# GpSimd takes two tiles of each quarter of scale1 and shift1 in place of TensorE

## The chip, the core and the metric

The kernel runs on one core of a Trainium2 chip. Its engines are TensorE (PE, matrix products into PSUM), VectorE (DVE), ScalarE (ACT) and GpSimd (POOL), each with its own instruction stream, and SyncE (SP), whose queue issues nearly all DMA transfers from HBM to SBUF. Streams wait for each other through semaphores. The metric is the device time of one execution in microseconds.

## What is computed

The reference is one decoder layer in float32 on 256 tokens of width 2048. What matters here is its start: a conditioning vector `c` gives shift and scale of the first normalization, and every projection needs the modulated input.

```python
c_act = jax.nn.silu(c)
mod = c_act @ w_ada[l] + b_ada[l]
shift1, scale1, gate1, shift2, scale2, gate2 = jnp.split(mod, 6, axis=-1)
h = modulate(rms_norm(x, norm1_gain[l]), shift1, scale1)     # h * (1 + scale) + shift
proj = h @ w_in[l]
aq, ak, av, gq, gk, gv, gr, glr, ga, gb = jnp.split(proj, offsets, axis=-1)
# attention, gated linear attention, their merge, output projection, ConvFFN follow
```

`shift1` and `scale1` are a vector of 2048 times a matrix of 2048 x 4096, 33.5 MB of weights that are used once.

## The kernel before

All weights stream from HBM in pieces of 512 KB. A **unit** is one piece, 256 rows by 512 columns: `load` (L361) brings it into one of four slots of `stage`, ScalarE rounds it to `w_hi` (`hi`, L596), DVE subtracts to get `w_lo` (`lo`, L924), and PE multiplies with both (`token_unit`, L1420; `unit`, L1437), in the first units with twelve matmuls of 512 columns. A slot is loaded again when `lo` has passed it (`lo_done`), and rounded again when PE has used it (`used`).

`scale1` and `shift1` come in eight **quarters** of 512 columns, first four of `scale1`, then four of `shift1`. A quarter is eight **parts** of 512 KB (two row tiles of 128 x 512) in the buffer `early`, one slot for each part. Each row tile is to be weighted with one column of `cact` and summed. DVE does that for most parts (`columns`, L968): one instruction per row tile, `tensor_scalar` for the first and `scalar_tensor_tensor` for the others, which add to `colacc`. PE does it for the parts in `PE_PARTS` (L65; two in the quarters up to 4, one in 5 to 7), with four one-column matmuls per row tile (`reduce_early`, L1480). Then PE adds up `colacc` over the partitions with four more (`sum_early`, L1495) into PSUM bank `b4`, and DVE takes the quarter from there (`take_scale`, L983; `take_shift`, L989). ScalarE forms the next four column tiles of the modulated input from it, and DVE their low half (`low_half`, L994).

The order of everything is written out by hand and each engine keeps it. DVE's order is L1005 to L1053: in turn `n` of the loop at L1017 it mixes the parts of quarter `n` with the subtractions of six units, `lo(6q - 5)` to `lo(6q)`, and ends with the taking-over. PE's is L1565 to L1594: after unit 6q - 2 of the running count it calls `reduce_early(q)`, for q from 1 to 7. SP's is L425 to L436: six units and eight parts for each quarter, in a fixed mix; an `early` slot is loaded again when the part of the quarter before has been used (L382 to L387: `col_done` for DVE's parts, `col_pe` for PE's), and a `stage` slot waits for `lo_done` of the unit four before. A wait in SP's stream holds up all loads behind it. GpSimd sets constants at the start (L540 to L551) and then waits for the attention bias (L554).

Of the kernel before, what the change touches and what calls it, by code (L numbers as in the profile page):

```python
# [14 lines left out]
P = 128  # L15
# [46 lines left out]


EARLY = 8
PE_PARTS = ((0, 1), (6, 7), (6, 7), (6, 7), (6, 7), (7,), (7,), (7,))  # L65
DVE_PARTS = tuple(tuple(p for p in range(EARLY) if p not in mine) for mine in PE_PARTS)
COLS_BEFORE = tuple(2 * sum(len(p) for p in DVE_PARTS[:q]) for q in range(9))


# [77 lines left out]
def layer(nc, x, c, rel, w_ada, b_ada, g1, w_in, qg, kg, sinks, wgk, bgk, ggla, wba, wbg, wo, g2,  # L147
# [17 lines left out]
    def sb(name, at, shape, dt=F32):  # L165
        return nc.alloc_sbuf_tensor_at(name, shape, dt, offset=base + int(at * KB))
# [32 lines left out]
    vt = sb("vt", 116, [P, 2, 2 * P])  # L199
    sq = sb("sq", 118, [P, NT, T])  # L200
    rstd = sb("rstd", 122, [P, NT, T])
    p1 = sb("p1", 118, [P, NT, 2 * P])
    p0 = sb("p0", 122, [P, NT, P])
    pt = sb("pt", 124, [P, 3, NB])
# [91 lines left out]
    with ExitStack() as ctx:  # L296
        def sem(name):
            return ctx.enter_context(nc.semaphore(name))
# [16 lines left out]
        xsq_done, n1_rstd, xs_dve, xs_act = sem("xsq_done"), sem("n1_rstd"), sem("xs_dve"), sem("xs_act")  # L315
        x_tr, xnT_ready = sem("x_tr"), sem("xnT_ready")
        early_full = [sem(f"early_full{i}") for i in range(EARLY)]
        col_done, col_pe, col_sum, col_taken = sem("col_done"), sem("col_pe"), sem("col_sum"), sem("col_taken")
        xahi_done, xa_ready = sem("xahi_done"), sem("xa_ready")
        ga_out, ga_saved, ga_in = sem("ga_out"), sem("ga_saved"), sem("ga_in")  # L320
        diag_ready, ga_row, ga_added, siga_done = sem("diag_ready"), sem("ga_row"), sem("ga_added"), sem("siga_done")
# [38 lines left out]
        def _(sp):  # L360
# [17 lines left out]
            def load_early(n):  # L378

                quarter, part = n // 8, n % 8  # L380
                col = D + quarter * NB if quarter < 4 else (quarter - 4) * NB
                if n >= EARLY:  # L382
                    before = DVE_PARTS[quarter - 1]
                    if part in before:
                        sp.wait_ge(col_done, COLS_BEFORE[quarter - 1] + 2 * (before.index(part) + 1))
                    else:
                        sp.wait_ge(col_pe, quarter)  # L387
                sp.dma_start(early[:, part], ada_k[:, 2 * part:2 * part + 2, col:col + NB]).then_inc(early_full[part], 16)

            def load_first(n):  # L390
# [32 lines left out]
            for n in range(3):  # L423
                load_first(n)
            for q in range(1, 8):  # L425
                for j in range(4):
                    load_early(8 * q + j)
                    load_first(6 * q - 3 + j)
                load_early(8 * q + 4)
                load_early(8 * q + 5)  # L430
                load_first(6 * q + 1)
                load_early(8 * q + 6)
                load_early(8 * q + 7)
                load_first(6 * q + 2)
                if q in (5, 6):
                    save_ga(q - 5)  # L436
                if q == 7:
                    save_ga(2)
                    save_ga(3)
                if q == 1:  # L440
                    sp.dma_start(vrows[0:88, 1, :], rows(conv_b[0], P)).then_inc(vec_in, 16)
                    sp.dma_start(vrows[88:104, 1, :], rows(g2[0], P)).then_inc(vec_in, 16)
                    sp.dma_start(vrows[104:112, 1, :], rows(bgk[0], P)).then_inc(vec_in, 16)
                    sp.dma_start(vrows[112:116, 1, :], rows(ggla[0], P)).then_inc(vec_in, 16)
                    for half in range(2):
                        cols = slice(half * DH, (half + 1) * DH)
                        sp.dma_start(vrows[116:117, 1, cols], qg).then_inc(vec_in, 16)
                        sp.dma_start(vrows[117:118, 1, cols], kg).then_inc(vec_in, 16)
                    for tap in range(3):
                        sp.dma_start(vrows[0:88, 2 + tap, :], rows(conv_w[0, tap], P)).then_inc(vec_in, 16)  # L450
                    sp.dma_start(relt[:], rel).then_inc(misc_in, 16)
                    sp.dma_start(hot[:], onehot).then_inc(misc_in, 16)
                    sp.dma_start(snkrow[:], sinks).then_inc(misc_in, 16)
                    sp.dma_start(wgl[:], w_in[0, :, C_GLR:C_GLR + LR].rearrange("(k p) n -> p k n", p=P)).then_inc(misc_in, 16)
                    sp.dma_start(wgk_s[:], wgk[0]).then_inc(misc_in, 16)  # L455
# [85 lines left out]
        def _(pool):  # L541
# [9 lines left out]
            pool.memset(eps[:], EPS).then_inc(consts, 1)  # L551

            pool.wait_ge(consts, 1)
            pool.wait_ge(bias_in, 16)  # L554
            pool.affine_select(out=bias[:, :, P:2 * P], in_=bias[:, :, P:2 * P], compare_op=ALU.is_ge, fill=MASKED,
                               base=0, pattern=[[0, HQ], [-1, P]], channel_multiplier=1).then_inc(bias_ready, 1)
# [363 lines left out]
        def _(dve):  # L920
# [96 lines left out]
            for q in range(1, 8):  # L1017
                if q > 1:
                    lo(u, 6 * q - 5)
                    if q < 5:  # L1020
                        xa_lo(2 * q - 2)
                        columns(q, 0)
                        xa_lo(2 * q - 1)
                    elif q == 5:
                        columns(q, 0)
                    else:
                        h_of(2 * q - 10)
                        columns(q, 0)
                        h_of(2 * q - 9)
                    lo(u, 6 * q - 4)  # L1030
                columns(q, 1)
                lo(u, 6 * q - 3)
                columns(q, 2)
                lo(u, 6 * q - 2)
                if q == 5:
                    h_of(0)
                columns(q, 3)
                lo(u, 6 * q - 1)
                if q == 5:
                    h_of(1)  # L1040
                columns(q, 4)
                columns(q, 5)
                lo(u, 6 * q)
                if q > 4:
                    columns(q, 6)
                if q < 4:
                    take_scale(q)
                else:
                    take_shift(q - 4)
# [353 lines left out]
        def _(pe):  # L1403
# [73 lines left out]
                    f = mm(b4[:, j:j + 1], acc[:, j * P:(j + 1) * P], ones[:, 0:1], True, True)  # L1477
                f.then_inc(mod_red, 1)

            def reduce_early(q):  # L1480

                if q:
                    pe.wait_ge(col_taken, q)
                for part in PE_PARTS[q]:
                    pe.wait_ge(early_full[part], 16 * (q + 1))
                    for r in range(2):
                        kt = 2 * part + r
                        for j in range(NT):
                            f = mm(b4[:, j:j + 1], early[:, part, r, j * P:(j + 1) * P], cact[:, kt:kt + 1],
                                   part == PE_PARTS[q][0] and r == 0 and j == 0)  # L1490
                f.then_inc(col_pe, 1)
                if q:
                    sum_early(q)

            def sum_early(q):  # L1495

                pe.wait_ge(col_done, COLS_BEFORE[q + 1])
                for j in range(NT):
                    f = mm(b4[:, j:j + 1], colacc[:, q % 2, j * P:(j + 1) * P], ones[:, 0:1], False, True)
                f.then_inc(col_sum, 1)  # L1500
# [9 lines left out]
            pe.wait_ge(c_in, 16 * 3)  # L1510
            pe.transpose(b7[:, 0:P], vrows[:, 0, :], ident[:]).then_inc(vec_tr, 1)
            pe.wait_ge(cact_ready, 1)
            reduce_early(0)
            for t in range(2):
                if t == 0:
                    pe.wait_ge(xs_dve, 1)
# [50 lines left out]
            for n in range(U_GA3):  # L1567
                if n % 3 == 0:
                    pe.wait_ge(xa_ready, n // 3 + 1)
                first_unit(n)  # L1570
                if n in (4, 10, 16):
                    reduce_early(n // 6 + 1)
                if n == 22:
                    reduce_early(4)
            pe.wait_ge(ga_out, 1)
            for n in range(U_GA3, U_QKV):
                first_unit(n)
                if n == 26:
                    pe.wait_ge(vec_in, 16 * 11)
                    for m, r in enumerate((118, 88, 88, 88)):  # L1580
                        pe.transpose(b7[:, m * P:m * P + r], vrows[0:r, 1 + m, :], ident[0:r, 0:r]).then_inc(vec_tr, 1)
                if n == 28:
                    reduce_early(5)
            for n in range(24):
                k, b = second_unit_of(n)
                pe.wait_ge(h_ready, k + 1)
                if n < 3:

                    pe.wait_ge(ga_out, n + 2)
                second_unit(n)  # L1590
                if n == 2:
                    reduce_early(6)
                if n == 8:
                    reduce_early(7)  # L1594
                if n == 16:
                    pe.wait_ge(misc_in, 16 * 5)
                    pe.wait_ge(vec_ready, 2)
                    mm(b7[0:HQ, 0:P], relt[:], hot[:], True, True).then_inc(rel_ps, 1)
                    mm(b7[:, P:P + HQ], ones[0:1, :], snkrow[:], True, True).then_inc(snk_ps, 1)
                if n == 20:  # L1600
                    pe.wait_ge(snk_ready, 1)
                    head_sums(0)
                if n == 23:
                    head_sums(1)
# [242 lines left out]
```

## Time and profile before

| | us |
|---|---|
| three runs | 1665.66, 1666.74, 1651.58 |
| their median | 1665.66 |
| the profiled execution | 1655.64 |
| its span, first to last instruction | 1653.7 |

The profile is of one execution. Its page gives the busy time of each engine. Views of the trace cut it down: a table of windows gives busy time, granted clock of TensorE (1.00 is 2.4 GHz, 0.50 is 1.2 GHz) and DMA traffic of any stretch; the order of time lists instructions, merged where the same kind repeats; the waits say who stood for whom. A matmul in float32 leaves two records, and the ends of matmuls are modelled, so starts are the better measure.

### The profile page before, as it was taken

To read this page: it belongs to the slowest core of one execution; us is meant where nothing else is said; L and a number is where in the kernel's file an instruction comes from. 1 tells how busy PE (TensorE), PEld (TensorE's weight loads), DVE (VectorE), ACT (ScalarE), POOL (GpSimd) and SP (SyncE) were. 2 spreads that over 40 slices of the span, in tenths; PEclk is the share of its full clock that TensorE was granted. 3 is DMA by queue.
4 is the path that set the end of the run, shared out by engine and by line. 5 is a ranking of instruction groups with operands and counts; after the bars stand their busy time and mean duration, and the time that the engine had idled before them with its cause. 6 is when DMAs were issued, how large, how long until landed. Compare 5 with 4: busy or idle time off the path is not lost.

```text
span 1653.7 us, 24307 instructions
## 1 busy us (share of the span) xinstructions
PE 1618.9 (98%) x9045; PEld 1407.4 (85%) x9045; DVE 1180.8 (71%) x1299; ACT 821.6 (50%) x973; POOL 31.9 (2%) x36
## 2 busy tenths in 40 slices
PE   6999999999999999999999899999999999999998
PEld 5888989987799978888887788888888888888887
DVE  5768746759868697898885776676766667789453
ACT  5335463357757644444345555555555555433332
POOL 0000001000012200000000000000000000000000
PEclk9889999989999999999999899999999999999999
DMA  9989878757556799998896466666666666899663
GB/s 332 322 324 337 294 222 297 260 182 248 202 187 222 239 330 338 349 342 323 323 333 205 128 194 189 190 190 190 190 190 190 188 188 189 297 374 341 202 205 114
DMA packets 195235, 411.72 MB, mean 249 GB/s; under 512 B 14754, under 2 KB 19406, under 8 KB 194654
## 3 DMA queue, kind: packets, MB, share of 16 engines
q1 hardware_dynamic: 190862, 407.37, 73.8%
q10 hardware_dynamic: 4304, 3.42, 0.9%
q8 instruction: 44, 0.72, 0.2%
q14 instruction: 25, 0.20, 0.0%
HBM read 405.23 MB, written 5.25 MB: 248 GB/s over the span
## 4 chain that ended last, share of the span: by engine, by line
PE 93%; DVE 2%; ACT 1%; DMA 1%; issue 1%; SPq 1%; ACTq 0%; DVEq 0%
PE ps L1405 92%; DMA early<-in_w_ada 1%; DVE w_lo L927 0%; ACT w_hi L601 0%; DVE colacc L981 0%; PE ps L1644 0%; ACT xnT L622 0%; PE ps L1521 0%; PE ps L1740 0%; SPq L455 0%; PE ps L1775 0%; DVE acc L938 0%; ACT p L780 0%; PE ps L1641 0%; ACT p L776 0%
## 5 line engine op out<-in xcount | busy, mean ns | idle before, releaser
L601 ACT ACTIVATE w_hi<-stage 128x1024 fp32r<-128x1024 f32 x528 | 556.9, 1059 | 730.1 <-PE ps L1405 683.3
L927 DVE TENSOR_TENSOR w_lo<-stage,w_hi 128x1024 fp32r<-128x1024 f32 x528 | 647.3, 1228 | 355.6 <-ACT w_hi L601 354.8
L1405 PE MATMUL ps<-h,w_hi 128*128 128x512 f32 x1408 | 489.8, 392 | 3.4 <-DVE h L1326 3.4
L1405 PE MATMUL ps<-h,w_lo 128*128 128x256 f32 x1408 | 394.9, 280 | 0.0
L1405 PEld LDWEIGHTS ps<-h,w_hi 128*128 128x128 f32 x1408 | 264.1, 188 | 62.1 <-issue 4.2
L1405 PEld LDWEIGHTS ps<-h,w_lo 128*128 128x128 f32 x1408 | 266.9, 190 | 0.0
L1405 PE MATMUL ps<-h_hi,w_hi 128*128 128x256 f32 x672 | 193.2, 288 | 0.0
L1405 PE MATMUL ps<-h_lo,w_hi 128*128 128x256 f32 x672 | 190.5, 283 | 0.0
L1405 PE MATMUL ps<-h_hi,w_lo 128*128 128x256 f32 x672 | 190.4, 283 | 0.0
L1405 PE MATMUL ps<-w_hi,h_hi 128*128 128x512 f32 (+1 forms) x416 | 170.0, 409 | 3.3 <-DVE h_lo L997 3.3
L1405 PE MATMUL ps<-w_hi,h_lo 128*128 128x512 f32 (+1 forms) x416 | 164.8, 396 | 0.0
L1405 PE MATMUL ps<-w_lo,h_hi 128*128 128x512 f32 (+1 forms) x416 | 164.7, 396 | 0.0
L1405 PE MATMUL ps<-w_hi,g_hi 128*128 128x512 f32 x352 | 137.8, 391 | 0.0
L1405 PE MATMUL ps<-w_lo,g_hi 128*128 128x512 f32 x352 | 137.0, 389 | 0.0
L1405 PE MATMUL ps<-w_hi,g_lo 128*128 128x512 f32 x352 | 137.0, 389 | 0.0
L1405 PEld LDWEIGHTS ps<-h_hi,w_hi 128*128 128x128 f32 x672 | 129.3, 192 | 1.4 <-issue 1.0
L1405 PEld LDWEIGHTS ps<-h_lo,w_hi 128*128 128x128 f32 x672 | 129.3, 192 | 0.6 <-issue 0.5
L1405 PEld LDWEIGHTS ps<-h_hi,w_lo 128*128 128x128 f32 x672 | 129.2, 192 | 0.0
L938 DVE SCALAR_TENSOR_TENSOR acc<-ada,cact,acc 128x1024 f32<-128x1024 f32 x90 | 117.3, 1303 | 0.4
L1405 PEld LDWEIGHTS ps<-w_hi,h_hi 128*128 128x128 f32 x416 | 82.6, 198 | 22.6 <-issue 5.4
L1405 PEld LDWEIGHTS ps<-w_hi,h_lo 128*128 128x128 f32 x416 | 82.4, 198 | 17.1 <-issue 1.4
L1405 PEld LDWEIGHTS ps<-w_lo,h_hi 128*128 128x128 f32 x416 | 82.0, 197 | 17.0
(252 smaller groups left out, 1823.6 us busy)
## 6 DMA issues: line engine op xcount, KB each, us to landing
stage<-in_w_in SPq DMA_DIRECT2D x184, 512.0 KB, 3.9
stage<-in_w_ffn_up SPq DMA_DIRECT2D x176, 512.0 KB, 3.7
ada<-in_w_ada SPq DMA_DIRECT2D x96, 512.0 KB, 5.9
stage<-in_w_ffn_down SPq DMA_DIRECT2D x88, 512.0 KB, 4.9
early<-in_w_ada SPq DMA_DIRECT2D x64, 512.0 KB, 7.3
ada<-in_w_in SPq DMA_DIRECT2D x32, 512.0 KB, 4.5
stage<-in_w_branch_gla SPq DMA_DIRECT2D x32, 512.0 KB, 6.1
stage<-in_w_out SPq DMA_DIRECT2D x32, 512.0 KB, 5.5
```

Of the source, the lines that this page charges most:

```text
L601: act.activation(w_hi[:, u.slot(k)], stage[:, u.slot(k)], ACT.Copy).then_inc(hi_done, 1)
L927: TT(w_lo[:, u.slot(k)], stage[:, u.slot(k)], w_hi[:, u.slot(k)].bitcast(F32), ALU.subtract).then_inc(lo_done, 1)
L938: STT(out=to[:], in0=tiles[:, a.slot(k)], scalar=cc, in1=to[:], op0=ALU.mult, op1=ALU.add).then_inc(ada_done, 1)
L1405: return pe.matmul(out, lhsT, rhs, start=start, stop=stop, skip_group_check=True)
```

## The change

From quarter 1 on, PE takes no part itself. GpSimd takes parts 5 and 7 of each of these quarters, and DVE the other six (one fewer than before in quarters 5 to 7). GpSimd weights a row tile in place with `tensor_scalar` and adds it with `tensor_tensor` to a sum of its own, `colacc_pool`, of two alternating buffers; the first row tile of a quarter is written straight to the sum. Between the two instructions it waits for its own semaphores. PE sums `colacc_pool` and then `colacc` over the partitions, with four matmuls each, at the places in its order where it called `reduce_early` before. SP's mix of loads is arranged anew, so that part 5 comes with part 2, part 6 with part 4, and part 7 alone, last but one load of the quarter; a slot of parts 5 and 7 is loaded again when GpSimd is done with it. GpSimd's waits for the bias stand behind all this in its stream.

```diff
@@ -62,8 +62,10 @@
 
 
 EARLY = 8
-PE_PARTS = ((0, 1), (6, 7), (6, 7), (6, 7), (6, 7), (7,), (7,), (7,))
-DVE_PARTS = tuple(tuple(p for p in range(EARLY) if p not in mine) for mine in PE_PARTS)
+PE_PARTS = ((0, 1), (), (), (), (), (), (), ())
+POOL_PARTS = ((), (5, 7), (5, 7), (5, 7), (5, 7), (5, 7), (5, 7), (5, 7))
+POOL_BEFORE = tuple(2 * sum(len(p) for p in POOL_PARTS[:q]) for q in range(9))
+DVE_PARTS = tuple(tuple(p for p in range(EARLY) if p not in PE_PARTS[q] + POOL_PARTS[q]) for q in range(8))
 COLS_BEFORE = tuple(2 * sum(len(p) for p in DVE_PARTS[:q]) for q in range(9))
 
 
@@ -199,6 +201,7 @@
     vt = sb("vt", 116, [P, 2, 2 * P])
     sq = sb("sq", 118, [P, NT, T])
     rstd = sb("rstd", 122, [P, NT, T])
+    colacc_pool = sb("colacc_pool", 122, [P, 2, NB])
     p1 = sb("p1", 118, [P, NT, 2 * P])
     p0 = sb("p0", 122, [P, NT, P])
     pt = sb("pt", 124, [P, 3, NB])
@@ -315,7 +318,8 @@
         xsq_done, n1_rstd, xs_dve, xs_act = sem("xsq_done"), sem("n1_rstd"), sem("xs_dve"), sem("xs_act")
         x_tr, xnT_ready = sem("x_tr"), sem("xnT_ready")
         early_full = [sem(f"early_full{i}") for i in range(EARLY)]
-        col_done, col_pe, col_sum, col_taken = sem("col_done"), sem("col_pe"), sem("col_sum"), sem("col_taken")
+        col_done, col_pe, col_pool = sem("col_done"), sem("col_pe"), sem("col_pool")
+        col_sum, col_taken = sem("col_sum"), sem("col_taken")
         xahi_done, xa_ready = sem("xahi_done"), sem("xa_ready")
         ga_out, ga_saved, ga_in = sem("ga_out"), sem("ga_saved"), sem("ga_in")
         diag_ready, ga_row, ga_added, siga_done = sem("diag_ready"), sem("ga_row"), sem("ga_added"), sem("siga_done")
@@ -380,11 +384,13 @@
                 quarter, part = n // 8, n % 8
                 col = D + quarter * NB if quarter < 4 else (quarter - 4) * NB
                 if n >= EARLY:
-                    before = DVE_PARTS[quarter - 1]
+                    before, pools = DVE_PARTS[quarter - 1], POOL_PARTS[quarter - 1]
                     if part in before:
                         sp.wait_ge(col_done, COLS_BEFORE[quarter - 1] + 2 * (before.index(part) + 1))
+                    elif part in pools:
+                        sp.wait_ge(col_pool, POOL_BEFORE[quarter - 1] + 2 * (pools.index(part) + 1))
                     else:
-                        sp.wait_ge(col_pe, quarter)
+                        sp.wait_ge(col_pe, 1)
                 sp.dma_start(early[:, part], ada_k[:, 2 * part:2 * part + 2, col:col + NB]).then_inc(early_full[part], 16)
 
             def load_first(n):
@@ -423,15 +429,10 @@
             for n in range(3):
                 load_first(n)
             for q in range(1, 8):
-                for j in range(4):
-                    load_early(8 * q + j)
-                    load_first(6 * q - 3 + j)
-                load_early(8 * q + 4)
-                load_early(8 * q + 5)
-                load_first(6 * q + 1)
-                load_early(8 * q + 6)
-                load_early(8 * q + 7)
-                load_first(6 * q + 2)
+                for k, parts in enumerate(((0,), (1,), (2, 5), (3,), (4, 6), (7,))):
+                    for part in parts:
+                        load_early(8 * q + part)
+                    load_first(6 * q - 3 + k)
                 if q in (5, 6):
                     save_ga(q - 5)
                 if q == 7:
@@ -551,6 +552,22 @@
             pool.memset(eps[:], EPS).then_inc(consts, 1)
 
             pool.wait_ge(consts, 1)
+            pool.wait_ge(cact_ready, 1)
+            for q in range(1, 8):
+                for n in range(2 * len(POOL_PARTS[q])):
+                    part, r = POOL_PARTS[q][n // 2], n % 2
+                    if r == 0:
+                        pool.wait_ge(early_full[part], 16 * (q + 1))
+                    if n == 0 and q > 2:
+                        pool.wait_ge(col_sum, q - 1)
+                    kt, to = 2 * part + r, colacc_pool[:, q % 2]
+                    if n:
+                        rows = early[:, part, r]
+                        own(pool.tensor_scalar(rows, rows, cact[:, kt:kt + 1], None, ALU.mult))
+                        pool.wait_ge(col_pool, POOL_BEFORE[q] + n)
+                        pool.tensor_tensor(to, to, rows, ALU.add).then_inc(col_pool, 1)
+                    else:
+                        pool.tensor_scalar(to, early[:, part, r], cact[:, kt:kt + 1], None, ALU.mult).then_inc(col_pool, 1)
             pool.wait_ge(bias_in, 16)
             pool.affine_select(out=bias[:, :, P:2 * P], in_=bias[:, :, P:2 * P], compare_op=ALU.is_ge, fill=MASKED,
                                base=0, pattern=[[0, HQ], [-1, P]], channel_multiplier=1).then_inc(bias_ready, 1)
@@ -1041,8 +1058,6 @@
                 columns(q, 4)
                 columns(q, 5)
                 lo(u, 6 * q)
-                if q > 4:
-                    columns(q, 6)
                 if q < 4:
                     take_scale(q)
                 else:
@@ -1477,23 +1492,24 @@
                     f = mm(b4[:, j:j + 1], acc[:, j * P:(j + 1) * P], ones[:, 0:1], True, True)
                 f.then_inc(mod_red, 1)
 
-            def reduce_early(q):
-
-                if q:
-                    pe.wait_ge(col_taken, q)
-                for part in PE_PARTS[q]:
-                    pe.wait_ge(early_full[part], 16 * (q + 1))
+            def reduce_early():
+
+                for part in PE_PARTS[0]:
+                    pe.wait_ge(early_full[part], 16)
                     for r in range(2):
                         kt = 2 * part + r
                         for j in range(NT):
                             f = mm(b4[:, j:j + 1], early[:, part, r, j * P:(j + 1) * P], cact[:, kt:kt + 1],
-                                   part == PE_PARTS[q][0] and r == 0 and j == 0)
+                                   part == PE_PARTS[0][0] and r == 0 and j == 0)
                 f.then_inc(col_pe, 1)
+
+            def sum_early(q):
+
                 if q:
-                    sum_early(q)
-
-            def sum_early(q):
-
+                    pe.wait_ge(col_taken, q)
+                    pe.wait_ge(col_pool, POOL_BEFORE[q + 1])
+                    for j in range(NT):
+                        mm(b4[:, j:j + 1], colacc_pool[:, q % 2, j * P:(j + 1) * P], ones[:, 0:1], j == 0)
                 pe.wait_ge(col_done, COLS_BEFORE[q + 1])
                 for j in range(NT):
                     f = mm(b4[:, j:j + 1], colacc[:, q % 2, j * P:(j + 1) * P], ones[:, 0:1], False, True)
@@ -1510,7 +1526,7 @@
             pe.wait_ge(c_in, 16 * 3)
             pe.transpose(b7[:, 0:P], vrows[:, 0, :], ident[:]).then_inc(vec_tr, 1)
             pe.wait_ge(cact_ready, 1)
-            reduce_early(0)
+            reduce_early()
             for t in range(2):
                 if t == 0:
                     pe.wait_ge(xs_dve, 1)
@@ -1569,9 +1585,9 @@
                     pe.wait_ge(xa_ready, n // 3 + 1)
                 first_unit(n)
                 if n in (4, 10, 16):
-                    reduce_early(n // 6 + 1)
+                    sum_early(n // 6 + 1)
                 if n == 22:
-                    reduce_early(4)
+                    sum_early(4)
             pe.wait_ge(ga_out, 1)
             for n in range(U_GA3, U_QKV):
                 first_unit(n)
@@ -1580,7 +1596,7 @@
                     for m, r in enumerate((118, 88, 88, 88)):
                         pe.transpose(b7[:, m * P:m * P + r], vrows[0:r, 1 + m, :], ident[0:r, 0:r]).then_inc(vec_tr, 1)
                 if n == 28:
-                    reduce_early(5)
+                    sum_early(5)
             for n in range(24):
                 k, b = second_unit_of(n)
                 pe.wait_ge(h_ready, k + 1)
@@ -1589,9 +1605,9 @@
                     pe.wait_ge(ga_out, n + 2)
                 second_unit(n)
                 if n == 2:
-                    reduce_early(6)
+                    sum_early(6)
                 if n == 8:
-                    reduce_early(7)
+                    sum_early(7)
                 if n == 16:
                     pe.wait_ge(misc_in, 16 * 5)
                     pe.wait_ge(vec_ready, 2)
```

## Rows read from the trace of the kernel before

**Rows 1.** Page, part 1: busy us, share of the span, instructions.
```profile
PE 1618.9 (98%) x9045; PEld 1407.4 (85%) x9045; DVE 1180.8 (71%) x1299; ACT 821.6 (50%) x973; POOL 31.9 (2%) x36
```

**Rows 2.** Windows, taking-over to taking-over: length, busy us (count) per engine, PE clock, DMA, GB/s.
```profile
50.00:74.60 24.60, 23.60 (x109) 20.15 (x109) 15.91 (x20) 8.60 (x11) 0.00 (x0) 0.85 1.05 387
74.61:98.79 24.18, 24.18 (x113) 20.57 (x114) 16.84 (x22) 9.33 (x12) 0.00 (x0) 0.85 0.90 320
98.79:122.95 24.16, 24.16 (x113) 20.58 (x114) 16.75 (x23) 11.16 (x14) 0.00 (x0) 0.85 0.86 304
122.95:144.96 22.01, 22.01 (x101) 18.36 (x102) 18.18 (x24) 10.52 (x13) 0.00 (x0) 0.88 0.91 324
144.96:166.21 21.25, 21.25 (x133) 19.35 (x133) 17.98 (x23) 10.61 (x13) 0.00 (x0) 0.91 0.95 336
166.21:187.53 21.32, 21.32 (x169) 21.32 (x170) 18.00 (x24) 9.71 (x12) 0.00 (x0) 0.93 1.02 371
```

**Rows 3.** Waits from 20 to 188 us: total us, times, longest.
```profile
DVE a L986 <- PE ps L1405: 16.7, 4, 6.5
DVE mod L992 <- PE ps L1405: 12.6, 4, 6.5
```

**Rows 4.** PE in order of time (start, us), and two windows with its clock.
```profile
93.68 3.62 PE L1405 MATMUL ps<-cact,early 128*128 128x1 f32 x32
97.17 1.59 PE L1405 MATMUL ps<-ones,colacc 128*128 128x1 f32 x8
99.19 0.63 PE L1405 MATMUL ps<-w_hi,h_lo 128*128 128x512 f32 x1
...
106.37 0.39 PE L1405 MATMUL ps<-w_hi,h_lo 128*128 128x512 f32 x1
...
117.48 0.39 PE L1405 MATMUL ps<-w_lo,h_hi 128*128 128x512 f32 x1
...
186.46 1.03 PE L1405 MATMUL ps<-ones,colacc 128*128 128x1 f32 x8
...
100.00:102.00 2.00, 2.00 (x6) 1.57 (x5) 1.46 (x4) 1.94 (x5) 0.00 (x0) 0.50 0.31 37
186.00:188.00 2.00, 2.00 (x19) 2.00 (x19) 0.47 (x2) 0.34 (x2) 0.00 (x0) 1.00 1.04 406
```

**Rows 5.** DVE in order of time; in brackets the idle time ahead.
```profile
98.79 0.16 DVE L986 TENSOR_TENSOR a<-ps,vec 128x4 f32<-128x4 f32 x1 [6.46 <-PE ps L1405]
...
162.45 1.53 DVE L981 SCALAR_TENSOR_TENSOR colacc<-early,cact,colacc 128x512 f32<-128x512 f32 x2
...
187.53 0.16 DVE L992 TENSOR_TENSOR mod<-ps,vec 128x4 f32<-128x4 f32 x1 [2.28 <-PE ps L1405]
```

**Rows 6.** GpSimd in order of time, later in the kernel.
```profile
486.61 1.04 POOL L577 COPY gvh<-gv 128x1024 f32<-128x1024 f32 x1
...
512.41 1.89 POOL L588 TENSOR_TENSOR osq<-osq 128x512 f32<-128x512 f32 x1 [8.90 <-ACT osq L810]
...
569.46 1.30 POOL L588 TENSOR_TENSOR osq<-osq 128x512 f32<-128x512 f32 x1 [8.90 <-ACT osq L810]
570.84 0.74 POOL L589 TENSOR_TENSOR osq<-osq 128x256 f32<-128x256 f32 x1
```

**Rows 7.** DVE in order of time, beside them.
```profile
511.93 1.22 DVE L927 TENSOR_TENSOR w_lo<-stage,w_hi 128x1024 fp32r<-128x1024 f32 x1
513.06 2.32 DVE L938 SCALAR_TENSOR_TENSOR acc<-ada,cact,acc 128x1024 f32<-128x1024 f32 x1
...
568.02 1.28 DVE L938 SCALAR_TENSOR_TENSOR acc<-ada,cact,acc 128x1024 f32<-128x1024 f32 x1
```

**Rows 8.** SP's queue in order of time, and DMA issues of 67 to 187 us.
```profile
174.84 0.98 SPq L388 DMA_DIRECT2D early<-in_w_ada  x2
...
early<-in_w_ada SPq DMA_DIRECT2D x38, 512.0 KB, 6.7
```

## The prediction

> **What bounds the kernel now.** The page of the whole execution comes first [rows 1]: TensorE (PE) is busy nearly all the time, VectorE (DVE) 71%. That average does not price this change, which lives in the first 190 us, so the next view is the table by stretch, cut from one taking-over of a quarter's sums (`take_scale`, `take_shift`) to the next [rows 2]. Call these stretches cycles 2 to 7, after the quarter that ends each. They last 24.6, 24.18, 24.16, 22.01, 21.25 and 21.32 us. PE is busy throughout from cycle 3 on, its mean clock is only 0.85 to 0.93, and DVE is idle 3 to 9 us of each, and GpSimd (POOL) does nothing.
>
> The waits [rows 3] name DVE's idle time: 29.3 us of the stage is DVE standing at `take_scale` or `take_shift` until PE has delivered the sums. PE's order of time shows what PE does meanwhile [rows 4]: in cycle 3, 32 records against `early` (16 matmuls, two records each) and 8 against `colacc`, from 93.68 to 98.6, about 5 us of matmuls with one column. Behind them the granted clock is 0.50, that is 1.2 GHz, and one matmul of a unit takes 0.63 us where it takes 0.39 before and after. Starts at 2.4 GHz are (117.48 - 106.37) / 49 = 0.227 us apart, so a unit of twelve is 2.72 us. In cycle 7 PE has half as many records against `early` and the clock stays at 1.00.
>
> So in cycles 3 and 4 PE paces: six units 16.3 us, the sums 5 us, and the lost clock some 3 us make 24.3, near the 24.2 seen. DVE needs 24.18 - 6.46 = 17.7 us of cycle 3 [rows 2, 5]. In cycle 7 DVE has a seventh tile, and stands only 2.28 us. Transfers are no bound but near: 14 loads of 512 KB are 7.34 MB, 19.0 us at the 387 GB/s of cycle 2, the one stretch in which the DMA engines were full [rows 2].
>
> **What is removed and added on PE.** Quarters 1 to 4 lose 16 matmuls against `early` each, 5 to 7 lose 8: 88 in all. Each of the seven gains 4, against `colacc_pool`: 28. A quarter's sum is then 16 records; 8 records take 1.03 us at the full clock in cycle 7 and 1.59 in cycle 3, partly at the low one [rows 4], so it takes 2.1 to 3.2 us; I take 2.1. PE alone would need 16.3 + 2.1 = 18.4 us a cycle.
>
> **What DVE gains and loses directly.** Quarters 1 to 4 keep six tiles on DVE. Quarters 5 to 7 lose one, two instructions, 1.53 us [rows 5]. DVE's own time to the end of its last subtraction is then 17.7 in cycle 3 and 21.32 - 2.28 - 1.53 = 17.5 in cycle 7. I take 17.6 for all from 3 on.
>
> **What GpSimd costs.** Per quarter it runs four `tensor_scalar` and three `tensor_tensor` on 128x512. The add is in the trace [rows 6]: 1.30 us alone, 1.89 beside a busy DVE. The multiply is not. The nearest one-input row is the copy of 128x1024, 1.04; with the fixed part that the adds of 512 and 256 columns imply (0.74 - (1.30 - 0.74) = 0.18) a copy of 512 is 0.61. A multiply might also cost as much as the add, 1.30. I take 0.61, since it has one tensor input as the copy has, and keep 1.30 as the upper end. About 6.3 us of work a quarter is no load for an idle engine. What it does to DVE is the point.
>
> In the trace the two engines take turns [rows 6, 7]. A GpSimd add is issued at 512.41, inside a DVE subtraction that runs to 513.15 at its normal 1.22, and ends at 514.30. The DVE instruction issued at 513.06 takes 2.32 us where the same instruction takes 1.28 with GpSimd quiet: DVE stood 1.04 us. So an add of 512 columns holds DVE up for 1.04, about 0.26 less than its own length, and a multiply by the same margin 0.35 to 0.45 (I take 0.45), at most 1.04. Per quarter that is 3 x 1.04 + 4 x 0.45 = 4.9 us, and 7.3 at the upper end. DVE issues back to back here, so nearly all of it lands on DVE; the only cover that could take much of it is DVE's standing time at the sums, which is what the change is to shorten. DVE then ends a cycle at 17.6 + 4.9 = 22.5.
>
> The Trainium skill has the rule: SBUF — State Buffer, section "SBUF: two separate sides", says that VectorE and GpSimd hold one pair of ports by an exclusive lock for a whole instruction and the other blocks. By it DVE would lose the full lengths, 4 x 0.61 + 3 x 1.30 = 6.3 us a quarter, 1.4 more than by the rows; the trace agrees on the blocking (2.32 against 1.28) and gives the smaller size. GPSIMD Engine Reference, section "Engine selection", advises VectorE for ordinary elementwise work, which speaks against this change.
>
> **The last tile.** Part 7 is now the last load before a quarter's sum and passes through GpSimd. Its place in SP's order hardly moves: it stays behind the load that waits for the cycle's fourth-last subtraction. In cycle 7 parts 6 and 7 are issued at 174.8 to 175.8, 8.6 to 9.6 us after the cycle's start, and a load lands 6.7 us after issue in the median [rows 8], so part 7 lands near 16. With half of part 5's hold before it I take 16.5. Then four GpSimd instructions, 2.9 us of hold, alternate with three DVE instructions of 0.75 to 1.22, some 2.5 us: done near 21.9. PE's 16 records, 2.1 us, and a hop of 0.1 bring the sums at 24.1. DVE, ready at 22.5, stands 1.6 us. Behind it wait the next subtractions, hence ScalarE's and SP's loads (their slots). PE itself waits at the sum for some 2 us or more, the weights of two further units ready behind it; after a pause it may lose clock as it does now, and the sum could take 3.5 instead of 2.1, which gives a cycle of 25.5. Were part 7 early enough to be no wait, the cycle would be 22.5. SP's new waits on `col_pool` cost nothing: a part's GpSimd work is over a quarter before its slot is loaded again; if not, every load behind it would stand.
>
> **The sum.** With 24.1 a cycle: cycles 3 and 4 change by -0.1 each, 5 by +2.1, 6 and 7 by +2.8 each, together +7.5. Cycles 1 and 2: the second is bound by transfers of unchanged size, DVE's added time lies in its waits, and PE's shorter sum is used up by GpSimd's last four instructions (about 4 us); I take 0, bounds -1.5 and +2.5. Behind quarter 7 PE paces again; a pause before its last sum can cost it clock that it does not lose now [rows 4]: half of 3 us, bounds 0 and 3. Together +9. At the lower end (cycle 22.5: -1.7, -1.7, +0.5, +1.2, +1.2, and -1.5) it is -2. At the upper (GpSimd's multiply as dear as its add: DVE done at 24.9, sums near 27.6: +3.4, +3.4, +5.6, +6.3, +6.3, with +2.5 and +3) it is +31.
>
> The profiled execution took 1655.64 us (span 1653.7), so its own sum is 1664.6. The three runs have a median of 1665.66, 10 above it, and lie 15 apart. I set the forecast on the mean of the four executions, 1659.9, and predict 1669.
>
> **Rivals.** (a) GpSimd paces: its multiply costs near the add, or part 7 lands 3 us later, and every cycle ends with DVE standing behind GpSimd's chain: +15 to +31, 1675 to 1691. For it: no row prices the multiply. Against: the copy's rate. Chance 0.27. (b) Faster: GpSimd and DVE do not hold each other up on these tiles. Then transfers pace at 19.0: -5.2, -5.2, -3, -2.3, -2.3, together -18, 1642. It decides once the hold is under some 1 us a quarter. Against it stands 2.32 for 1.28, with the same kind of DVE instruction. Chance 0.08. (c) A small gain: part of GpSimd's work falls into DVE's pauses and cycles end near 21.5: -2.7, -2.7, -0.5, +0.2, +0.2, with -1.5, so -7, 1653. Chance 0.10. (d) The forecast, -2 to +14: 0.55.
>
> **How the numbers follow.** A measurement of this kernel can tell about 1%, 17 us, from no change. The likeliest case alone spans 1658 to 1674. For 8 in 10 the range takes in (c) and most of (a): 1650 to 1690. Faster is (b), 0.08; same is (d), (c) and the lowest of (a), 0.65; slower the rest of (a), 0.27.
>
> **What would show it.** Right: `colacc` instructions and subtractions of DVE lengthened by 0.4 to 1.0 us in places, DVE's busy time in cycles 3 to 7 near 22 us, the wait for PE's sums down from 6.5 to 1 or 2 us, PE idle before each sum, GpSimd's adds near 1.9 us. Wrong: DVE instructions still at 0.75 and 1.22 and cycles near 19 to 20 us would show the hold mis-sized; GpSimd multiplies over 1 us, or DVE standing 3 us or more at the sums, would show (a); waits of SP on `col_pool` would show a cost that I put at nothing.

## The result, and the profile after

The changed kernel takes 1688.3 us (median of four executions) where the kernel before takes 1665.7. The ratio is 1.0163, with an interval of 1.0121 to 1.0205: slower by 1.6%. The profiled execution took 1687.98, 32.3 above the one before. The medians differ by less, 22.6, since executions of one kernel lie up to 15 us apart (1651.58 to 1666.74 before); the profiled executions of all the kernels here differ by up to 18 us behind the stage of the change, so the times of the stage are the finer measure.

First the page, part 1 (busy us, share of the span, instructions), then the windows from one taking-over of a quarter's sums to the next, cycles 1 to 7, which answer [rows 2].

```profile
PE 1615.7 (96%) x8925; PEld 1399.8 (83%) x8925; DVE 1195.0 (71%) x1293; ACT 821.5 (49%) x973; POOL 116.4 (7%) x85
```

```profile
25.51:56.00 30.49, 20.33 (x77) 16.88 (x78) 20.12 (x24) 11.67 (x15) 12.55 (x7) 0.76 0.93 310
56.00:83.11 27.11, 22.84 (x89) 18.90 (x90) 19.76 (x22) 9.33 (x12) 13.20 (x7) 0.81 0.87 301
83.11:110.18 27.07, 21.34 (x89) 17.86 (x90) 19.72 (x23) 9.34 (x12) 12.37 (x7) 0.82 0.77 271
110.18:137.15 26.97, 21.46 (x89) 17.91 (x90) 18.39 (x23) 11.16 (x14) 12.53 (x8) 0.82 0.78 273
137.15:163.38 26.23, 21.98 (x93) 18.36 (x94) 18.18 (x21) 10.51 (x13) 11.99 (x8) 0.83 0.85 301
163.38:190.06 26.68, 22.62 (x125) 20.41 (x126) 19.46 (x22) 10.62 (x13) 11.21 (x7) 0.82 0.84 294
190.06:218.69 28.63, 23.18 (x161) 23.01 (x162) 18.32 (x21) 9.70 (x12) 11.44 (x7) 0.80 0.63 222
```

The loss lies here. The last taking-over is at 218.69 where it was at 187.53 [rows 5], 31.2 us later. Cycle by cycle, against the kernel before: 1 +7.0 (it lasted 23.5, from 25.34 to 48.87), 2 +1.4 (it lasted 25.7, from 48.87 to 74.61; the first window of [rows 2] starts only at 50.00), 3 +2.9, 4 +2.8, 5 +4.2, 6 +5.4, 7 +7.3. The rest of the kernel adds about 1 us. PE, which had no idle time from cycle 3 on, now pauses 4 to 6 us in each, its clock is lower, and no engine is busy throughout.

The waits from 20 to 219 us (total us, times, longest) answer [rows 3]. The last line is from the waits of SP's queue.

```profile
PE ps L1420 <- POOL colacc_pool L568: 36.5, 7, 7.2
DVE mod L1009 <- PE ps L1420: 31.3, 4, 9.3
DVE a L1003 <- PE ps L1420: 21.9, 4, 7.7
...
SPq L394 <- POOL colacc_pool L568: 0.4, 2, 0.2
```

DVE stood 29.3 us at the sums before; it stands 53.2 now. What it waits for is PE, and PE waits for GpSimd. SP's new waits come to 0.4 us, next to nothing, as the prediction had it.

The end of cycle 6 in order of time (start and length in us; in brackets the idle time ahead), for DVE, GpSimd and PE, shows the chain.

```profile
177.77 3.56 DVE L998 SCALAR_TENSOR_TENSOR colacc<-early,cact,colacc 128x512 f32<-128x512 f32 x4
181.24 2.32 DVE L944 TENSOR_TENSOR w_lo<-stage,w_hi 128x1024 fp32r<-128x1024 f32 x1
190.06 0.16 DVE L1009 TENSOR_TENSOR mod<-ps,vec 128x4 f32<-128x4 f32 x1 [6.50 <-PE ps L1420]
...
179.31 1.56 POOL L566 TENSOR_SCALAR early<-early,cact 128x512 f32<-128x512 f32 x1 [11.50 <-DMA early<-in_w_ada]
180.96 1.52 POOL L568 TENSOR_TENSOR colacc_pool<-colacc_pool,early 128x512 f32<-128x512 f32 x1
182.46 2.53 POOL L566 TENSOR_SCALAR early<-early,cact 128x512 f32<-128x512 f32 x1
185.07 1.26 POOL L568 TENSOR_TENSOR colacc_pool<-colacc_pool,early 128x512 f32<-128x512 f32 x1
...
186.48 1.83 PE L1420 MATMUL ps<-ones,colacc_pool 128*128 128x1 f32 x8 [4.05 <-POOL colacc_pool L568]
188.18 1.84 PE L1420 MATMUL ps<-ones,colacc 128*128 128x1 f32 x8
```

```profile
186.00:188.00 2.00, 1.52 (x8) 1.55 (x8) 0.00 (x0) 0.00 (x0) 0.33 (x1) 0.50 1.06 402
```

Part 7 lands at 179.31, 15.9 us into the cycle. GpSimd's four instructions end at 186.33, 7.0 us later. PE has paused 4.05 us by then, and its 16 records take 3.5 us, since 8 of them now take 1.83 where they take 1.03 at the full clock [rows 4]: the window has the granted clock at 0.50, that is 1.2 GHz, behind this pause. DVE has been done since 183.56 and stands 6.50 us.

Two groups of DVE and the three of GpSimd over the stage (count, busy us, mean ns):

```profile
L998 DVE SCALAR_TENSOR_TENSOR colacc<-early,cact,colacc 128x512 f32<-128x512 f32 x77 | 64.1, 833 | 2.2
L944 DVE TENSOR_TENSOR w_lo<-stage,w_hi 128x1024 fp32r<-128x1024 f32 x43 | 60.3, 1401 | 2.1 <-ACT w_hi L618 2.1
...
L566 POOL TENSOR_SCALAR early<-early,cact 128x512 f32<-128x512 f32 x21 | 42.2, 2010 | 67.8 <-DMA early<-in_w_ada 67.8
L568 POOL TENSOR_TENSOR colacc_pool<-colacc_pool,early 128x512 f32<-128x512 f32 x21 | 30.9, 1470 | 1.7
L570 POOL TENSOR_SCALAR colacc_pool<-early,cact 128x512 f32<-128x512 f32 x7 | 12.4, 1778 | 57.6 <-DMA early<-in_w_ada 57.6
```

And two of GpSimd's instructions in cycle 7, while DVE stands at the sum (from 209.39 to 218.69):

```profile
212.06 1.56 POOL L566 TENSOR_SCALAR early<-early,cact 128x512 f32<-128x512 f32 x1
213.70 1.26 POOL L568 TENSOR_TENSOR colacc_pool<-colacc_pool,early 128x512 f32<-128x512 f32 x1
```

DVE's weighting has a mean of 0.833 us where it was 0.750, and the subtraction of 1.401 where it was 1.219 in this stage: 77 x 0.083 + 43 x 0.182 = 14.2 us, some 2 us a cycle. That is the hold, and it is under half of what was forecast. GpSimd's multiply has a mean of 2 us; alone (212.06) it takes 1.56, more than the add's 1.26. What lengthens it is DVE: the multiply issued at 182.46 takes 2.53, beside the subtraction that runs to 183.56. Four instructions alone are some 5.8 us (twice 212.06 to 214.96), so about 1.2 of the tail's 7.0 is GpSimd standing behind DVE.

### The profile page after: what moved, and what is told of

The parts are those of the page before. It is cut to its first block, busy times and chain, and to the rows that moved or that the text cites. A ratio compares the mean times of both kernels' runs of the same rounds, so it can differ in the third digit from the quotient of the medians.

```text
span 1686.3 us, 24133 instructions
## 1 busy us (share of the span) xinstructions
PE 1615.7 (96%) x8925; PEld 1399.8 (83%) x8925; DVE 1195.0 (71%) x1293; ACT 821.5 (49%) x973; POOL 116.4 (7%) x85
## 4 chain that ended last, share of the span: by engine, by line
PE 85%; issue 4%; DVE 4%; POOL 3%; DMA 2%; ACT 2%; SPq 1%; ACTq 0%; DVEq 0%; POOLq 0%
PE ps L1420 84%; DMA early<-in_w_ada 2%; DVE colacc L998 1%; POOL early L566 1%; POOL colacc_pool L568 1%; DVE w_lo L944 1%; ACT w_hi L618 0%; POOL colacc_pool L570 0%; PE ps L1660 0%; ACT xnT L639 0%; PE ps L1756 0%; PE ps L1537 0%; ACT hr L650 0%; PE ps L1791 0%; DVE acc L955 0%
## 5 line engine op out<-in xcount | busy, mean ns | idle before, releaser
L944 DVE TENSOR_TENSOR w_lo<-stage,w_hi 128x1024 fp32r<-128x1024 f32 x528 | 657.8, 1248 | 353.1 <-ACT w_hi L618 352.4
L1420 PE MATMUL ps<-h,w_lo 128*128 128x256 f32 x1408 | 390.7, 277 | 0.0
```

The source lines that it names most:

```text
L944: TT(w_lo[:, u.slot(k)], stage[:, u.slot(k)], w_hi[:, u.slot(k)].bitcast(F32), ALU.subtract).then_inc(lo_done, 1)
L1420: return pe.matmul(out, lhsT, rhs, start=start, stop=stop, skip_group_check=True)
```

## The experiments

Each experiment is compared with executions of the kernel before that were timed beside it (medians 1657.1 us for e1 to e4, 1657.3 for e5 to e8, 1660.6 for e9 to e11), as a ratio. On that scale the changed kernel is at 1.0163 (with the 1657.1 it would be 1.0188, within its interval). A "tile" of GpSimd or DVE here is a part, two row tiles. "Last taking-over" is the time in the profile at which DVE takes quarter 7: 187.53 before, 218.69 after. Two theories stood: **T**, the tail (part 7's landing, GpSimd's four instructions and PE's sum stand in a row and DVE behind them), and **L**, the hold (DVE stands while a GpSimd instruction runs, as in [rows 6, 7]).

**e1: GpSimd's tiles loaded early.** Only SP's order is changed.

```diff
-                for k, parts in enumerate(((0,), (1,), (2, 5), (3,), (4, 6), (7,))):
+                for k, parts in enumerate(((0,), (5,), (7, 1), (2,), (3, 4), (6,))):
```

> The changed kernel with one edit: SP loads GpSimd's tiles 5 and 7 among the first of each quarter and DVE's tile 6 last. Theory T (the tail: part 7 lands some 16 us into a cycle, then GpSimd's four instructions take 7.0 us and PE's sum 3.5 us, and DVE stands 6.5 us behind them): with DVE's two short instructions at the end in place of GpSimd's chain, a cycle falls from 27 to 23 to 25 us, the time from 1688 to some 1665 to 1675. Theory L (the lock: DVE standing while GpSimd holds the ports is what costs): the same GpSimd work still holds DVE up, so the time stays within 5 us of 1688. The busy time of DVE per cycle rises under both, since GpSimd now works while DVE does.

Measured: 1662.7 us, ratio 1.0026 (1.0003 to 1.0050), last taking-over 189.92. This one line of SP's order gives back 29 us of the stage. The windows of its cycles 4 and 7, three of its waits, and DVE's and GpSimd's order of time in its cycle 6:

```profile
98.99:121.77 22.78, 21.00 (x89) 17.49 (x90) 21.33 (x22) 11.16 (x14) 13.12 (x7) 0.87 0.94 324
167.19:189.92 22.73, 21.23 (x161) 21.15 (x161) 20.63 (x21) 9.71 (x12) 13.18 (x7) 0.90 0.95 338
```

```profile
PE ps L1420 <- DVE colacc L998: 14.6, 7, 2.9
DVE a L1003 <- PE ps L1420: 2.8, 3, 1.1
DVE mod L1009 <- PE ps L1420: 1.1, 2, 0.6
```

```profile
154.71 1.88 DVE L998 SCALAR_TENSOR_TENSOR colacc<-early,cact,colacc 128x512 f32<-128x512 f32 x2
156.51 2.32 DVE L944 TENSOR_TENSOR w_lo<-stage,w_hi 128x1024 fp32r<-128x1024 f32 x1
158.75 1.96 DVE L998 SCALAR_TENSOR_TENSOR colacc<-early,cact,colacc 128x512 f32<-128x512 f32 x2
...
153.09 3.05 POOL L566 TENSOR_SCALAR early<-early,cact 128x512 f32<-128x512 f32 x1
156.22 1.52 POOL L568 TENSOR_TENSOR colacc_pool<-colacc_pool,early 128x512 f32<-128x512 f32 x1
157.73 2.53 POOL L566 TENSOR_SCALAR early<-early,cact 128x512 f32<-128x512 f32 x1
```

GpSimd does the same work, but now while DVE does its own. DVE stands at PE's sums for 3.9 us in all, where it was 53.2, and PE now waits for DVE's tiles. DVE is the engine that paces: busy 21.3 us in cycle 4 where it was 16.75 [rows 2], and 20.6 in cycle 7 where it was 18.0 with a seventh tile. Beside an add, a subtraction takes 2.32 instead of 1.22; beside a multiply, two weightings take 1.88 or 1.96 instead of 1.53. T stands for the changed kernel's loss. The hold is real too: DVE's time, lengthened by it, is what keeps this kernel from being better than the one before.

**e2: copies in place of multiplies.** This kernel leaves out the weights of parts 5 and 7.

```diff
-                        own(pool.tensor_scalar(rows, rows, cact[:, kt:kt + 1], None, ALU.mult))
+                        own(pool.tensor_copy(rows, rows))
...
-                        pool.tensor_scalar(to, early[:, part, r], cact[:, kt:kt + 1], None, ALU.mult).then_inc(col_pool, 1)
+                        pool.tensor_copy(to, early[:, part, r]).then_inc(col_pool, 1)
```

> The changed kernel with GpSimd's multiplies by cact replaced by copies of the same rows (parts 5 and 7 are then summed without their weights). Theory T with the price of the multiply as the mis-sized term: a copy of 128x512 takes about 0.61 us alone where the multiply takes 1.56, two of them stand in the tail, so a cycle is 2 to 4 us shorter, 14 to 28 us over seven cycles: 1660 to 1674. If the price of the multiply is not what matters (the sum at the low clock and the landing of part 7 are), the time is 1683 to 1690.

Measured: ratio 1.0104 (1.0066 to 1.0142), 1680.8 us, last taking-over 206.97, 11.7 us earlier than in the changed kernel: 1.7 a cycle, just under the 2 to 4 expected. By the time it lies between the two outcomes expected, and its interval overlaps the changed kernel's; the profiled execution, at 1685.67 the longest of its eight, takes 9.4 us more than the changed kernel's behind the last taking-over. So the 11.7 rests on the stage of one profile each. GpSimd's tail in its cycle 5:

```profile
147.58 0.61 POOL L566 COPY early<-early 128x512 f32<-128x512 f32 x1 [11.55 <-DMA early<-in_w_ada]
148.27 1.62 POOL L568 TENSOR_TENSOR colacc_pool<-colacc_pool,early 128x512 f32<-128x512 f32 x1
149.84 1.07 POOL L566 COPY early<-early 128x512 f32<-128x512 f32 x1
150.99 2.12 POOL L568 TENSOR_TENSOR colacc_pool<-colacc_pool,early 128x512 f32<-128x512 f32 x1
```

The copy costs the 0.61 us that the prediction took for the multiply. With it the tail is 147.58 to 153.11, 5.5 us, the 5.4 of the prediction, instead of 7.0. So the price of the multiply is one mis-sized term, worth about 12 of the 31 us by the stage, and not the whole.

**e3 and e4: GpSimd not awaited, and GpSimd idle.** In e3 PE neither waits for the quarter's sum of GpSimd nor adds it; in e4 GpSimd has no tiles either. Both kernels leave parts 5 and 7 out of `scale1` and `shift1`.

```diff
-                    pe.wait_ge(col_pool, POOL_BEFORE[q + 1])
-                    for j in range(NT):
-                        mm(b4[:, j:j + 1], colacc_pool[:, q % 2, j * P:(j + 1) * P], ones[:, 0:1], j == 0)
+                    pe.wait_ge(col_pool, POOL_BEFORE[q])
...
```

> The changed kernel in which GpSimd does all its work, but PE neither waits for the sum of GpSimd in its quarter nor adds it (parts 5 and 7 are left out of scale1 and shift1; the slots still wait for GpSimd). What is left of GpSimd is the hold on DVE alone. Theory T: DVE lost only 2.3 us a cycle to GpSimd in the changed kernel, so a cycle is 17.6 + 2.3 + about 1.5 = 21.5 us and the time some 1650. Theory L: freed of standing at the sums, DVE now meets all of GpSimd's work, 4 x 1.3 + 3 x 1.0 = 8.2 us a cycle, and a cycle is 26 to 27 us, the time 1680 to 1690. The lock alone is this run less e4.

> As e3, and GpSimd does none of its 49 instructions either (parts 5 and 7 are loaded and left out of the sums). Both theories: DVE needs 17.6 us a cycle and then transfers pace at about 19 us, so 1637 to 1650, the time that GpSimd could at best have given. If the load order or PE's sum at its place were the cause and not GpSimd, it would stay above 1670.

Measured: e3 ratio 0.9959 (0.9929 to 0.9989), last taking-over 180.14; e4 ratio 0.9861 (0.9809 to 0.9912), last taking-over 166.31. The windows of e4's cycles 4 to 6:

```profile
88.88:107.41 18.53, 17.78 (x81) 14.26 (x81) 16.75 (x23) 10.03 (x13) 0.00 (x0) 1.00 1.05 387
107.41:126.52 19.11, 17.85 (x85) 14.66 (x85) 16.84 (x22) 11.43 (x14) 0.00 (x0) 1.00 1.05 389
126.52:146.06 19.54, 17.95 (x117) 16.34 (x117) 16.75 (x22) 10.40 (x13) 0.00 (x0) 1.00 1.05 391
```

With GpSimd's tiles gone, cycles 4 to 6 last 18.5 to 19.5 us and the DMA engines are full at 387 to 391 GB/s: the 19.0 of rival (b) is about what a free third engine would have reached there. What GpSimd's instructions cost when no sum waits for them is e3 less e4: 13.8 us of the stage, 2.0 a cycle. The hold itself is larger, since transfers bound e4: DVE's busy time over cycles 1 to 7 is 143.95 us in e3 and 119.05 in e4, 3.6 a cycle. What the waiting for them costs (PE's eight added records included) is the changed kernel less e3: 218.69 - 180.14 = 38.6 us. e3 came where T put it (1649.2 for some 1650); e4, at 1633.7, a little below the 1637 to 1650 that both theories gave. L's 26 to 27 us a cycle for e3 are not seen (20.1 to 24.0), since the multiply holds DVE for much less than its length.

**e5: the sums one unit later.** The changed kernel with PE's calls of `sum_early` behind unit 6q - 1.

```diff
-                if n in (4, 10, 16):
+                if n in (5, 11, 17):
                     sum_early(n // 6 + 1)
...
```

> The changed kernel with one edit: PE adds up each quarter's sums one unit later in its order (behind unit 6q - 1), so that a unit whose weights are ready covers part of PE's wait for GpSimd. Theory T, with PE's pause and the low clock behind it as part of the tail: the 16 records run at the full clock in 2.1 us where they took 3.5, a cycle is 1.4 us shorter (25.5), and the ratio to the kernel before falls from 1.016 to 1.008 to 1.012. If the pause and its clock cost nothing, because GpSimd's chain alone sets the end, the ratio stays at 1.015 to 1.018 and DVE's waits at the sums stay near 6.5 us.

Measured: ratio 1.0142 (1.0099 to 1.0185), last taking-over 219.31: no change that can be told. PE's sum of its cycle 3 and DVE's taking-over behind it:

```profile
106.78 1.84 PE L1420 MATMUL ps<-ones,colacc_pool 128*128 128x1 f32 x8 [2.23 <-POOL colacc_pool L568]
108.47 1.85 PE L1420 MATMUL ps<-ones,colacc 128*128 128x1 f32 x8
...
110.36 0.16 DVE L1003 TENSOR_TENSOR a<-ps,vec 128x4 f32<-128x4 f32 x1 [7.75 <-PE ps L1420]
```

The unit fills part of the pause (2.23 us idle instead of 4 to 6), but the sum still waits for GpSimd, still runs at the low clock (0.51 from 106.70 to 110.30), and DVE stands 6.4 to 9.6 us at the sums. So this run does not say what the low clock costs, as it was meant to; that PE's place in the order is no cure, it does say.

**e8: the load order alone.** The kernel before with the changed kernel's order of loads.

> The kernel before with the changed kernel's order of loads and nothing else. Theory T: the order in itself is harmless where PE takes the last part in 1.8 us, ratio 0.997 to 1.004. If the order of loads in itself delays DVE's tiles or starves the units, ratio 1.006 or more and waits of DVE for transfers of early show up.

Measured: ratio 0.9978 (0.9956 to 1.0000), last taking-over 185.58. The order by itself does no harm. Part 7 comes last of the parts before too; what matters is which engine has it.

**e6 and e7: all tiles on DVE.** Built on the kernel before; e7 adds the later sum.

```diff
-PE_PARTS = ((0, 1), (6, 7), (6, 7), (6, 7), (6, 7), (7,), (7,), (7,))
+PE_PARTS = ((0, 1), (), (), (), (), (), (), ())
...
                 lo(u, 6 * q)
-                if q > 4:
-                    columns(q, 6)
+                columns(q, 6)
+                columns(q, 7)
```

> The kernel before with all eight parts of quarters 1 to 7 on DVE, none on PE or GpSimd (PE's sum keeps its place). If a row tile on GpSimd costs DVE about as much standing as doing it itself (0.75 us), this does as well as the best use of GpSimd: DVE needs 17.6 + 3.0 = 20.6 us, with PE's 8 records behind it some 21.8 us a cycle, ratio to before 0.993 to 0.998. If DVE is the scarcer engine than the rows of before say, cycles reach 23 to 24 us and the ratio is 1.000 to 1.005.

> As e6, with PE's sum one unit later as in e5. If PE's pause ahead of the sum matters when DVE is the last to finish, this is 0.5 to 1.5 us a cycle better than e6, ratio 0.990 to 0.996; if not, the two agree within 0.002.

Measured: e6 ratio 0.9982 (0.9953 to 1.0011), last taking-over 187.08; e7 0.9959 (0.9933 to 0.9985), last taking-over 183.62. e7 in its last cycle:

```profile
161.74:183.62 21.88, 20.65 (x153) 20.48 (x154) 19.49 (x26) 9.59 (x12) 0.00 (x0) 0.89 0.97 344
...
183.62 0.16 DVE L992 TENSOR_TENSOR mod<-ps,vec 128x4 f32<-128x4 f32 x1 [1.21 <-PE ps L1405]
```

DVE with all eight tiles is busy 19.4 to 19.8 us in cycles 2 to 7; with six tiles and GpSimd beside it, it was busy 20.0 to 21.3 (e1). Over cycles 1 to 7 DVE is busy 138.45 us in e7 and 146.62 in e1, against 119.05 in e4, which has six tiles and an idle GpSimd: doing the two tiles itself costs DVE 2.8 us a cycle, having GpSimd do them 3.9. e7 is faster than both kernels, by 0.4% against the one before, an effect just clear of its interval. Whether the later sum is what makes it so is not settled: the intervals of e6 and e7 overlap.

**e9, e10, e11: three more arrangements.** e9 leaves one part of each quarter on PE, with the later sum. e10 is e9 with DVE's next subtraction ahead of the taking-over. e11 is e1 with the later sum.

```diff
-PE_PARTS = ((0, 1), (6, 7), (6, 7), (6, 7), (6, 7), (7,), (7,), (7,))
+PE_PARTS = ((0, 1), (7,), (7,), (7,), (7,), (7,), (7,), (7,))
...
```

> The kernel before with one part of each quarter on PE (two before in quarters 1 to 4), seven on DVE, and PE's sum one unit later. By the reading that each engine has a budget per cycle: DVE 17.6 + 1.5 = 19.1 us, PE 16.3 + 2.9 = 19.2, transfers 19.0, with 1 to 2 us of standing some 20.5 us a cycle, ratio to before 0.987 to 0.993, better than all eight on DVE (0.996). If PE's sum with 24 records costs its clock again, it is 0.995 to 1.000.

> As e9, and DVE does the next subtraction ahead of taking the sums over and the first tile of the next quarter behind it, so that its standing at the sums is covered by work that is ready. If DVE's standing is what is left on the path, 1 to 2 us a cycle less than e9, ratio 0.980 to 0.988; if PE or transfers pace by now, the same as e9 within 0.002.

> The changed kernel with GpSimd's tiles loaded early (as e1) and PE's sum one unit later: the best that GpSimd's two tiles could do in this order of work. By the hold of 3.8 us a cycle seen in e1, DVE still needs 21.4 us and more, ratio to before 0.996 to 1.002, not better than the same tiles on DVE without GpSimd (e7, 0.996). If GpSimd's help pays once its tail is gone, it is 0.993 or lower.

Measured: e9 0.9972 (0.9946 to 0.9998), e10 0.9989 (0.9963 to 1.0016), e11 0.9997 (0.9972 to 1.0022). The budgets added up for e9 and e10 promised 0.980 to 0.993 and were wrong. e9 is in the range of its other outcome, in which PE's sum costs its clock again, and the clock is 0.86 in its cycles 1 to 4. DVE also still stands 4.9 us there at the sums of quarters 2 to 4, since PE adds them up one after the other with its units, and a budget leaves that order out. Which of the two holds e9 back is not told apart. e10 moved the standing without removing it (4.2 us). e11 is as expected: with the tail gone, GpSimd's help brings nothing that can be told. Its cycles 5 to 7 have PE at the full clock (1.00) and last 22.6 to 23.9 us, no less than e1's at 0.88 to 0.93 (22.6 to 22.8): where DVE paces, these runs show no cost of PE's low clock.

## Why the prediction was wrong, point by point

The forecast was 1669 and no change that can be told; rival (a), "GpSimd paces", came to pass, at 1688 within its 1675 to 1691, with a chance of 0.27, and by both signs that were named for it: multiplies over 1 us, and DVE standing 3 us or more at the sums. That its upper end, +31, is so near the 32.3 of the profiled executions is luck: it was made of a hold of 7.3 us a cycle and +2.5 for cycles 1 and 2, and the runs have a hold of 2, a longer tail, and 8.3. The steps in order:

- **What bounds the kernel before**: right. PE paces cycles 3 and 4, and transfers are the next bound; e4 shows them at 19 us.
- **GpSimd's prices**: the add was right (1.26 to 1.30 alone). The multiply was mis-sized: 0.61 was taken from the copy, and 1.56 was measured, above even the upper end of 1.30. That one tensor input makes a multiply as cheap as a copy was an assumption that no row bore out. e2 puts it at about 12 us of the 31, by the stage of one profile.
- **The hold on DVE**: the mechanism was right and the size, 4.9 us a cycle, somewhat high for a GpSimd that works beside DVE: 3.9 in e1 over cycles 1 to 7, at most 4.6 (DVE is busy 21.3 in its cycle 4 against 16.75 before). The 1.04 for an add is 1.10. The 0.45 for a multiply is near the 0.35 to 0.43 measured by luck: it was the length of 0.61 less a margin, and by that margin the 1.56 would have given some 1.3. In the changed kernel the hold is about 2 a cycle, because much of GpSimd's work falls where DVE already stands.
- **Part 7's landing**: 16.5 us into a cycle was forecast; it was 15.6 to 17.9 in cycles 2 to 7 (15.9 in cycle 6, 17.9 in cycle 7, 207.96 less 190.06). Right.
- **The tail**: this step failed. It gave GpSimd 5.4 us, measured 7.0, and PE's sum 2.1 us, measured 3.5 at the low clock that the prediction had named as a possibility and left out of the sum. In cycle 6, 15.9 + 7.0 + 0.15 + 3.5 + 0.1 is the 26.7 seen; the forecast was 24.1. Over cycles 3 to 7 that is 15 us. e1 shows that the tail is what cost: with the same work of GpSimd and no tail, the last taking-over is 29 us earlier. How much of it is the low clock alone stays open, since e5 did not remove it.
- **Cycles 1 and 2 at nothing**: this failed as well, by 8.3 us; the 7.0 of cycle 1 are the largest miss of any one cycle. Cycle 1 went from 23.5 to 30.5. Part 7 of quarter 1 reaches GpSimd at 45.42, 19.9 us into the cycle, its chain ends at 52.27 and the sum runs to 56.0; before, PE had both its parts summed and taken over by 48.87. The prediction looked at cycle 2, which transfers bind, and wrote its answer for both. Cycle 2 then passed the delay on. In e1 cycle 1 is back at 25.7 us.
- **Behind quarter 7**: +1.5 was taken; it is 1.2 (32.3 in all, less 31.2).
- **Slips in the working**: the 24.6 of cycle 2 is cut at 50.00 and not at the taking-over, from which the cycle lasts 25.7; no sum uses it. The upper end's 27.6 is given without its working. The 0.65 for "same" is (c) and (d) alone, with nothing of (a) in it.

SBUF — State Buffer of the Trainium skill, section "SBUF: two separate sides", says that the pair of ports is locked for a whole instruction. For the add that nearly holds here (1.10 of its 1.26 us). For the multiply it does not: 1.56 us of GpSimd cost DVE 0.35 to 0.43. The advice in the Trainium skill's GPSIMD Engine Reference, section "Engine selection", to leave elementwise work to VectorE, was the better guide: the ratio is 0.9959 in e7 and 0.9997 in e11, though their intervals overlap, and DVE's busy time is the smaller in e7.

## What to carry to other kernels

Work moved to an idle engine has two prices that its idleness does not show: what it takes from the engine that it holds up (here 1.1 us of DVE for an add, where DVE does the whole row tile in 0.75), and the length of its chain if it gets the tile that arrives last. Give the slow engine the tiles that land first, and check the price of each kind of instruction by a row of its own: here a copy stood for a multiply that costs two and a half times as much. And sum every cycle, the first too, as a chain from landing to taking-over; engine budgets alone missed twice here (e9, e10).

## What the runs showed of the hardware

GpSimd's multiply of 128x512 by a column of scalars takes 1.56 us alone, the add of two such tiles 1.26, the copy 0.61 at its shortest (e2): the multiply, with one tensor input, costs more than the add with two. And how long GpSimd holds DVE up does not follow the length of its instruction: 1.10 us for the add of 1.26, about 0.4 for the multiply of 1.56. In cycle 6 of the changed kernel the multiply runs from 179.31 to 180.87; DVE's weighting issued at 179.40 takes 1.14, and the next, issued at 180.57 with the multiply still running, its usual 0.75. DVE holds GpSimd up as well: the multiply at 182.46 takes 2.53, 1.0 more, beside a subtraction that was issued 1.2 us earlier.
